# Shared expert blocks set between own ones, two-pass layer norms and router weights as the stationary side, in a two-part transformer kernel

## The chip, the cores and the metric

The kernel runs on one core of a Trainium2 chip. All its data is float32 in HBM. The metric is the device time of one execution in microseconds (us). TensorE (PE) multiplies matrices out of SBUF into the eight banks of PSUM, VectorE (DVE) and ScalarE (ACT) move and change data, GpSimd (POOL) issues the indirect transfers, and SyncE (SP) issues the large loads.

## What is computed

One call computes two blocks of two layers each on x of 256 tokens by 1024 features. The first block is attention, a layer norm, a mixture of experts and a layer norm again; the second is a chain of SwiGLU, mLSTM and Mamba sublayers, which the change doesn't touch. The parts that matter:

```python
def first_block(...):
    alpha = (2.0 * DEPTH) ** 0.25
    for l in range(DEPTH):                       # DEPTH = 2
        h = _mixing(x, ...)
        x = _layernorm(alpha * x + h, ln1_g[l], ln1_b[l])
        m = _hier_moe(x, w_group[l], b_group[l], w_expert[l], b_expert[l], w1[l], w3[l], w2[l])
        x = _layernorm(alpha * x + m, ln2_g[l], ln2_b[l])

def _layernorm(x, g, b):
    mu, var = mean(x), mean(square(x - mu))
    return (x - mu) * rsqrt(var + LN_EPS) * g + b

# _hier_moe: 16 experts (4 groups of 4), the best 2 of the best group for every token
g_logits = x @ w_group + b_group
e_logits = x @ w_expert + b_expert
# for each expert e and its tokens xb:
h = silu(xb @ w1[e]) * (xb @ w3[e])              # w1, w3: 1024 x 512
y = h @ w2[e]                                    # w2: 512 x 1024
```

## The kernel before

The two layers of the first block run in a hardware loop. In each, `first_layer_tensor`, `first_layer_scalar`, `first_layer_vector`, `expert_sync` and `over_pool` hold the work of the five engines in program order; semaphores tie them together.

**Expert blocks.** The 512 pairs of token and expert are set into blocks of 64 rows. Each of the 16 experts has one block of its own, an "own" block, whose expert is known when the kernel is built. Seven more blocks, "over" or shared ones, take what an expert has beyond 64 rows; which expert such a block belongs to is known only at run time. The order is written out in `SEQUENCE`: own 0, over 0, own 1, own 2, over 1, own 3, and so on, and at the end own 12, over 6, own 13, own 14, own 15: 23 blocks.

A block has three steps on PE: `up` (64 tokens by w1 and w3, L1112 for an own block and L1125 for an over block), `turn` (two transposes of the hidden values, L1133) and `down` (by w2, L1157). PE's program for block i is: up(i+1), down(i), turn(i+1). Between up and turn, ACT takes the SiLU (L1190) and DVE multiplies (L1243); between turn and down DVE copies (L1247); after down ACT copies the result (L1198) and stores it to `ybuf` in HBM.

**Weights of own blocks.** They come in units of 2 MiB, two transfers of 1024 KB each: unit 3e is the first half of w1 and w3 of expert e, 3e+1 the second half, 3e+2 is w2. There are four places for them (`fixed_w`), so unit u takes the place of unit u-4. SP issues the units strictly in order (`expert_sync`, L1036 and L1040), and before unit u it waits until PE has used unit u-4:

```python
if (u - 4) % 3 == 0:
    sp.wait_ge(first_half_used, t.fixed.at((u - 4) // 3 + 1))
elif (u - 4) % 3 == 1:
    sp.wait_ge(up_done, t.block.at(i + 1))
else:
    sp.wait_ge(down_done, t.block.at(i + 2))
```

So the first unit of expert f+2 (unit 3f+6) takes the place of unit 3f+2, the w2 of expert f, and is issued when down(f) has ended.

**Weights of over blocks.** They come in six chunks of 1 MiB a block, four for up and two for down, by indirect transfers that POOL issues (`over_pool`, L1067). A chunk whose block has no expert has all its rows out of bounds, and the transfer moves nothing. There are three places (`over_w`): chunk n is issued when PE has used chunk n-3.

**Around the blocks.** `route_tensor` transposes X (L609) and multiplies it, as the stationary side, with the 20 router columns in three products (L440 to L442 under `product`), 2 token tiles by 8 feature blocks. `route_scalar` makes Xh, the high part of X; DVE takes Xl = X - Xh (L1805). `route_vector` then picks the experts and places in a chain of some hundred small instructions; its last part (L1896 to L1912) finds the rows of the over blocks' weights. `expert_vector` makes the pick matrices (L1219, L1222), PE gathers the tokens with them (L1093), and the blocks begin. `layer_norm_vector` normalizes in three passes over Y; the gain and the shift rows are spread over all partitions by PE (`row_tensor`, L646) into the same two banks, 6 and 7, one after the other.

Of the kernel before, what the change touches and what calls it, by code (L numbers as in the profile page):

```python
# [21 lines left out]
P = 128  # L22
# [7 lines left out]
class Tally:  # L30
# [13 lines left out]
    def add(self, n=1):  # L44
# [4 lines left out]
           "act_step", "dve_step", "head", "group", "gathered", "block", "even", "odd", "fixed", "chunk", "ada")  # L49


class Tallies:


    def __init__(self):
# [5 lines left out]
        self.ada = Tally()  # L61
# [3 lines left out]
                    self.gathered, self.block, self.even, self.odd, self.fixed, self.chunk, self.ada)  # L65
# [93 lines left out]
def build(nc, A, out):  # L159
# [19 lines left out]
    with ctx:  # L179
# [67 lines left out]
        moe_y = temp[:, 2048:3072].rearrange("p (a n) -> p a n", n=512)  # L247
        y_rows = [proj_all[:, 2048 * k:2048 * (k + 1)].rearrange("p (t n) -> p t n", t=NT) for k in range(2)]
# [116 lines left out]
        y_moved = sem("y_moved")  # L365
        y_stored = [sem(f"y_stored{k}") for k in range(2)]
# [9 lines left out]
        N_BLOCKS = len(SEQUENCE)  # L376
        GROUPS = (0, 2, 1)
        ybuf = nc.dram_tensor("ybuf", (N_BLOCKS * 64, D), F32, kind="Internal").ap()
        MOE = (3, 12, 23, 12, 11, 16, 42, 5)
        LAYER = (60, 24, 13, 7, 7, 14, 4, 0, 0, 6, 13, 21, 20) + MOE  # L380
        SYNC_LAYER = (60, 24, 13, 0, 0, 0, 0, 0, 0, 0, 0, 0, 0) + MOE
        END_STEPS = 100
# [259 lines left out]
        def row_tensor(pe, t, layer, r):  # L642
            pe.wait_ge(row_used, t.row.at(1))
            pe.wait_ge(y_used, t.y.at(0, 2) + 2)
            for h in range(2):
                last = nc.tensor.matmul(ps[:, 6 + h, :],  # L646
                                        ident[:, r:r + 1].to_broadcast([P, P]),
                                        rows[:, layer, h * 512:(h + 1) * 512], start=True, stop=True)
            last.then_inc(row_ready, 1)
            t.add(row=1)  # L650

        ROW = ps[:, 6:8, :].rearrange("p b n -> p (b n)")
# [43 lines left out]
        def layer_norm_vector(dve, t):  # L696
# [21 lines left out]
            for tt in range(NT):  # L718
                last = nc.vector.tensor_tensor(X[:, tt, :], Y[:, tt, :], ROW, ALU.add)
# [9 lines left out]
        def layer_norm_tensor(pe, t, layer, g):  # L729
            row_tensor(pe, t, layer, g)  # L730
            row_tensor(pe, t, layer, g + 1)
            t.add(dve_step=2, act_step=1)
# [282 lines left out]
        def expert_sync(sp, t, l):  # L1015
# [4 lines left out]
            for u in range(3 * E):  # L1020
# [4 lines left out]
                elif u > 3:  # L1025
                    i = SEQUENCE.index((True, (u - 4) // 3))
# [15 lines left out]
            t.add(group=3, gathered=12, block=N_BLOCKS, even=12, odd=11, chunk=6 * N_OVER, ada=5)  # L1042

        def over_pool(pool, l):
# [3 lines left out]

            pool.wait_ge(over_rows, l + 1)
            for o in range(N_OVER):  # L1050
                for c in range(6):
# [4 lines left out]
                    if n >= 3:  # L1056
                        o_, c_ = (n - 3) // 6, (n - 3) % 6
                        l_, o_ = o_ // N_OVER, o_ % N_OVER
                        i = l_ * N_BLOCKS + SEQUENCE.index((False, o_))
                        if c_ == 3:  # L1060
                            pool.wait_ge(up_done, i + 1)
                        elif c_ == 5:
                            pool.wait_ge(down_done, i + 2)
                        else:
                            pool.wait_ge(over_used, 4 * (l_ * N_OVER + o_) + min(c_, 3) + 1)
# [4 lines left out]
            pool.wait_ge(y_stored[0], 32 * 12 * (l + 1))  # L1070
            pool.wait_ge(y_stored[1], 32 * 11 * (l + 1))
# [6 lines left out]
        def expert_tensor(pe, t):  # L1078
# [21 lines left out]
            def up(i, fixed, chunk):  # L1100
                mine, x = SEQUENCE[i]
                out = ps[:, i % 2, :]
                columns = XG[x // 8 if mine else 2][:, :, (x % 8) * 64:(x % 8 + 1) * 64]
                if mine:
                    for a in range(2):
                        u = 3 * fixed + a
                        pe.wait_ge(fixed_ready[u % 4], t.fixed.at(0, 96, 4) + 32 * (u // 4 + 1))
                        w = fixed_w[u % 4]
                        for j in range(4 * a, 4 * a + 4):
                            for hf in range(2):  # L1110
                                c = (j % 4) * 512 + hf * 256
                                last = nc.tensor.matmul(out[64 * hf:64 * hf + 64, :], columns[:, j, :],  # L1112
# [1569 lines left out]
```

## Time and profile before

| what | value |
| --- | --- |
| median of 3 runs | 3035.82 us (3026.95 to 3036.16) |
| the profiled execution's own time | 3032.8 us |
| its span, first to last instruction | 3031.0 us |
| mean granted TensorE clock | 0.856 of full speed |
| PE busy | 2428.1 us, 80% of the span |
| expert blocks of layer 0 | 411.9 to 729.7 us |
| expert blocks of layer 1 | 1158.8 to 1480.3 us |

A "granted clock" of 1.00 is TensorE at 2.4 GHz, 0.50 at 1.2 GHz; a stretch that holds both has a value between them. Times inside the profile are us from the span's start.

### The profile page before, as it was taken

What the parts mean: (1) busy time and instruction counts of PE and PEld (TensorE: products, weight loads), DVE (VectorE), ACT (ScalarE), POOL (GpSimd) and SP (SyncE); (2) the same over time, 40 slices, a digit from 0 to 9 for tenths busy, and PEclk for the clock granted to TensorE, in tenths of its full rate; (3) what the DMA queues carried; (4) which work ended last, traced back from release to release, by engine and by line L of the source; (5) the groups of instructions that cost most, each with busy time, mean ns of one, the idle gap of its engine ahead of it and who ended that gap; (6) DMA issues with size and microseconds to landing.
All of it is one profiled execution on the core that took longest, in us unless ns stands there. A gap on an engine that the chain in (4) does not pass through costs nothing.

```text
span 3031.0 us, 30225 instructions
## 1 busy us (share of the span) xinstructions
PE 2428.1 (80%) x11346; PEld 1659.7 (55%) x11346; DVE 1223.2 (40%) x1674; ACT 841.0 (28%) x1039; POOL 126.1 (4%) x138
## 2 busy tenths in 40 slices
PE   6886688885888568888489976689989877788797
PEld 5653543331755344333168764468768767656686
DVE  3535420001444451000255553355555546554555
ACT  3324210001332311000033332343343333323433
POOL 4000011110000000111000000000000000000000
PEclk9878689997888769999789986789989988658899
DMA  8657248886456526888535432045445443202453
GB/s 196 203 179 259 87 159 333 322 332 250 142 199 221 197 111 238 348 323 324 227 111 184 162 125 70 28 135 184 139 139 181 138 139 100 70 0 84 136 183 111
DMA packets 216514, 535.54 MB, mean 177 GB/s; under 512 B 24226, under 2 KB 63954, under 8 KB 190912
## 3 DMA queue, kind: packets, MB, share of 16 engines
q1 hardware_dynamic: 193584, 507.74, 47.3%
q0 software_dynamic: 14880, 12.90, 1.7%
q10 hardware_dynamic: 7920, 13.18, 1.2%
q8 instruction: 79, 1.29, 0.2%
q14 instruction: 51, 0.42, 0.0%
HBM read 602.42 MB, written 13.11 MB: 203 GB/s over the span
## 4 chain that ended last, share of the span: by engine, by line
PE 70%; DVE 11%; DMA 8%; ACT 4%; issue 3%; DVEq 3%; ACTq 0%; SPq 0%; POOLq 0%; POOL 0%
PE ps L440 14%; PE ps L441 13%; PE ps L442 13%; PE ps L1112 8%; PE ps L1157 6%; DMA moe_w<-in_w,over_row 4%; PE ps L1125 3%; DMA ring<-in_ada_w 2%; DVE w_lo L418 2%; PE ps L874 2%; PE ps L1093 1%; ACT w_hi L411 1%; PE ps L609 1%; PE ps L2348 1%; PE ps L1461 1%
## 5 line engine op out<-in xcount | busy, mean ns | idle before, releaser
L418 DVE TENSOR_TENSOR w_lo<-ring,w_hi 128x2048 fp32r<-128x2048 f32 (+4 forms) x232 | 502.1, 2169 | 602.4 <-ACT w_hi L411 598.3
L411 ACT CAST w_hi<-ring 128x2048 fp32r<-128x2048 f32 (+4 forms) x232 | 418.1, 1807 | 692.0 <-PE ps L442 662.0
L440 PE MATMUL ps<-w_hi,XTh 128*128 128x512 f32 (+5 forms) x1248 | 481.9, 386 | 20.3 <-DVE XTl L632 11.8
L441 PE MATMUL ps<-w_lo,XTh 128*128 128x512 f32 (+5 forms) x1248 | 477.8, 383 | 0.0
L442 PE MATMUL ps<-w_hi,XTl 128*128 128x512 f32 (+5 forms) x1248 | 477.3, 382 | 0.0
L440 PEld LDWEIGHTS ps<-w_hi,XTh 128*128 128x128 f32 x1248 | 242.2, 194 | 69.5 <-DVE XTl L632 10.8
L442 PEld LDWEIGHTS ps<-w_hi,XTl 128*128 128x128 f32 x1248 | 241.8, 194 | 45.4
L441 PEld LDWEIGHTS ps<-w_lo,XTh 128*128 128x128 f32 x1248 | 242.8, 195 | 43.0
L1243 DVE TENSOR_TENSOR feat<-feat,ps 128x256 f32<-128x256 f32 x46 | 19.4, 421 | 446.4 <-ACT feat L1190 446.4
L440 PE MATMUL ps<-w_hi,hTh 128*128 128x512 f32 x352 | 139.2, 396 | 11.2 <-DVE hTl L822 10.4
L1190 ACT ACTIVATE feat<-ps 128x256 f32<-128x256 f32 x46 | 17.6, 383 | 440.5 <-PE ps L1112 239.7
L1125 PE MATMUL ps<-moe_w,wide 128*64 128x256 f32 x448 | 78.4, 511 | 75.5 <-DMA moe_w<-in_w,over_row 75.5
L442 PE MATMUL ps<-w_hi,hTl 128*128 128x512 f32 x352 | 138.1, 392 | 0.0
L441 PE MATMUL ps<-w_lo,hTh 128*128 128x512 f32 x352 | 138.0, 392 | 0.0
L874 PE MATMUL ps<-ring,mid 128*32 128x512 f32 x576 | 95.1, 701 | 42.9 <-DMA ring<-in_ada_w 32.5
L1112 PE MATMUL ps<-moe_w,feat 128*64 128x512 f32 x384 | 90.5, 622 | 16.3 <-DMA moe_w<-in_w 16.3
L1157 PE MATMUL ps<-moe_w,feat 128*64 128x512 f32 x384 | 97.5, 654 | 0.0
L1125 PEld LDWEIGHTS ps<-moe_w,wide 128*64 128x64 f32 x448 | 38.8, 180 | 105.6 <-DMA moe_w<-in_w,over_row 81.9
L609 PE MATMUL ps<-ident,Y 128*128 128x128 f32 x96 | 23.6, 428 | 80.1 <-DVEq L2044 60.8
L1112 PE MATMUL ps<-moe_w,proj 128*64 128x512 f32 x384 | 85.7, 595 | 1.9 <-DVE feat L1230 1.9
L609 PE MATMUL ps<-ident,wide 128*128 128x128 f32 x80 | 19.6, 427 | 82.8 <-DVEq L1734 42.0
L835 DVE SCALAR_TENSOR_TENSOR Y<-ps,Y 128x512 f32<-128x512 f32 x96 | 66.0, 688 | 48.7 <-PE ps L442 48.7
(434 smaller groups left out, 3427.5 us busy)
## 6 DMA issues: line engine op xcount, KB each, us to landing
moe_w<-in_w SPq DMA_DIRECT2D x144, 1024.0 KB, 9.8
ring<-in_ffn_w SPq DMA_DIRECT2D x128, 1024.0 KB, 5.1
ring<-in_ada_w SPq DMA_DIRECT2D x72, 1024.0 KB, 6.8
proj<-in_w SPq DMA_DIRECT2D x48, 1024.0 KB
ring<-in_w_in SPq DMA_DIRECT2D x32, 948.0 KB, 5.1
ring<-in_mb_w_in SPq DMA_DIRECT2D x20, 1024.0 KB, 5.4
ring<-in_ml_w_in SPq DMA_DIRECT2D x12, 1024.0 KB, 5.1
ybuf<-temp ACTq DMA_DIRECT2D x92, 128.0 KB, 7.0
```

The source lines that it names most:

```text
L411: nc.scalar.copy(w_hi[:, i, 0:n], ring[:, j, 0:n]).then_inc(hi_ready, 1)
L418: nc.vector.tensor_tensor(w_lo[:, i, 0:n], ring[:, j, 0:n], w_hi[:, i, 0:n].bitcast(F32), ALU.subtract).then_inc(raw_used, 1)
L440: nc.tensor.matmul(out, sh, mh, start=start, stop=False)
L441: nc.tensor.matmul(out, sh, ml, start=False, stop=False)
L442: return nc.tensor.matmul(out, sl, mh, start=False, stop=stop)
L609: last = nc.tensor.transpose(ps[:, 4 + g % 2, c:c + P], src, ident[:, :])
L835: nc.vector.scalar_tensor_tensor(yy, ps[:, 6 + tt, :], weight(tt), yy, ALU.mult, ALU.add).then_inc(y_used, 1)
L874: done_ = nc.tensor.matmul(ps[32 * j:32 * j + 32, 7, :], c_wide[:, feature, at_column:at_column + 32], piece[:, q, :], start=start, stop=stop)
L1093: last = nc.tensor.matmul(ps[:, 2 + j % 2, 0:n], x[:, tt, j, :], pick[:, g % 2, tt, 0:n], start=(tt == 0 and x is Xh), stop=(tt == NT - 1 ...
L1112: last = nc.tensor.matmul(out[64 * hf:64 * hf + 64, :], columns[:, j, :], w[:, :, c:c + 256], start=(j == 0), stop=(j == KD - 1))
L1125: last = nc.tensor.matmul(ps[64 * hf:64 * hf + 64, bank, m * 256:(m + 1) * 256], columns[:, j, :], w[:, c:c + 256], start=(j == 0), stop=( ...
L1157: last = nc.tensor.matmul(ps[64 * nh:64 * nh + 64, 6 + i % 2, :], hT[:, q, hf * 64:(hf + 1) * 64], w[:, c:c + 512], start=(hf == 0 and q = ...
```

## The change

Four edits. (1) Over blocks no longer stand in the order as blocks of their own. PE's program for own block f is now: first half of up(f+1), an over chunk's work, second half of up(f+1), another, down(f), another, turn(f+1), so that one over block is spread over two own blocks. Over blocks have their own banks, buffers and semaphores. SP's waits name own blocks alone; the four places for units of 2 MiB and the three for chunks stay. (2) A layer norm takes two passes, and the shift row gets banks 4 and 5. (3) The router's weights are the stationary side; the result of 20 by 256 is copied by DVE and turned back by PE. Xl moves from DVE to POOL, and POOL copies the next layer's router weights into the first place. (4) The part of the route that finds the over blocks' rows moves behind the first two pick matrices.

```diff
-        SEQUENCE = []
-        for i in range(N_OVER):
-            SEQUENCE += [(True, 2 * i), (False, i), (True, 2 * i + 1)]
-        SEQUENCE += [(True, 14), (True, 15)]
+        N_BLOCKS = E + N_OVER
...
-        def row_tensor(pe, t, layer, r):
-            pe.wait_ge(row_used, t.row.at(1))
-            pe.wait_ge(y_used, t.y.at(0, 2) + 2)
+        def row_tensor(pe, t, layer, r, bank):
+            if bank == 6:
+                pe.wait_ge(row_used, t.row.at(1))
+                pe.wait_ge(y_used, t.y.at(0, 2) + 2)
...
+            dve.wait_ge(row_ready, t.row.at(2))
+            for tt in range(NT):
+                last = nc.vector.scalar_tensor_tensor(Y[:, tt, :], Y[:, tt, :], mv[:, tt, 0:1], LN_GAIN,
+                                                      ALU.subtract, ALU.mult)
+            last.then_inc(row_used, 1)
+            dve.drain()
             dve.wait_ge(act_did, t.act_step.at())
             for tt in range(NT):
-                nc.vector.tensor_scalar(Y[:, tt, :], Y[:, tt, :], mv[:, tt, 0:1], rs[:, 2, tt:tt + 1],
-                                        ALU.subtract, ALU.mult)
-            dve.drain()
-            dve.wait_ge(row_ready, t.row.at(1))
-            for tt in range(NT):
-                last = nc.vector.tensor_tensor(Y[:, tt, :], Y[:, tt, :], ROW, ALU.mult)
-            last.then_inc(row_used, 1)
-            dve.drain()
-            dve.wait_ge(row_ready, t.row.at(2))
-            for tt in range(NT):
-                last = nc.vector.tensor_tensor(X[:, tt, :], Y[:, tt, :], ROW, ALU.add)
+                last = nc.vector.scalar_tensor_tensor(X[:, tt, :], Y[:, tt, :], rs[:, 2, tt:tt + 1], LN_SHIFT,
+                                                      ALU.mult, ALU.add)
...
     expert_sync:
                     if (u - 4) % 3 == 0:
                         sp.wait_ge(first_half_used, t.fixed.at((u - 4) // 3 + 1))
                     elif (u - 4) % 3 == 1:
-                        sp.wait_ge(up_done, t.block.at(i + 1))
+                        sp.wait_ge(up_done, t.fixed.at((u - 4) // 3 + 1))
                     else:
-                        sp.wait_ge(down_done, t.block.at(i + 2))
+                        sp.wait_ge(down_done, t.fixed.at((u - 4) // 3 + 2))
...
     over_pool:
+            pool.wait_ge(xh_ready, l + 1)
+            for tt in range(NT):
+                last = nc.gpsimd.tensor_tensor(Xl[:, tt, :, :], X[:, tt, :].rearrange("p (f j) -> p j f", j=KD),
+                                               Xh[:, tt, :, :].bitcast(F32), ALU.subtract)
+            last.then_inc(xl_ready, 1)
             pool.wait_ge(over_rows, l + 1)
+            if l + 1 < L:
+                nc.gpsimd.tensor_copy(wr_h[:, 0, :, :], wr_h[:, l + 1, :, :].bitcast(F32))
+                nc.gpsimd.tensor_copy(wr_l[:, 0, :, :], wr_l[:, l + 1, :, :].bitcast(F32)).then_inc(params_ready, 1)
...
+                        pool.wait_ge(over_used, n - 2)
...
     expert_tensor:
+            up(0, 0)
+            up(0, 1)
             turn(0)
-            for i in range(N_BLOCKS):
-                if i + 1 < N_BLOCKS:
-                    up(i + 1, fixed[i + 1], chunk[i + 1])
-                down(i, fixed[i], chunk[i])
-                if i + 1 < N_BLOCKS:
-                    turn(i + 1)
+            for f in range(E):
+                o = f // 2
+                shared, opens = o < N_OVER, f % 2 == 0
+                if f + 1 < E:
+                    up(f + 1, 0)
+                if shared:
+                    over_up(o, 0 if opens else 3)
+                if f + 1 < E:
+                    up(f + 1, 1)
+                if shared and opens:
+                    over_up(o, 1)
+                elif shared:
+                    over_turn(o)
+                down(f)
+                if shared and opens:
+                    over_up(o, 2)
+                elif shared:
+                    over_down(o, 0)
+                if f + 1 < E:
+                    turn(f + 1)
+                if shared and not opens:
+                    over_down(o, 1)
...
+            def over_up(o, c):
+                n = 6 * o + c
+                pe.wait_ge(over_ready[n % 3], t.chunk.at(n + 3, 16, 3))
+                columns = XG[2][:, :, o * 64:(o + 1) * 64]
+                m, a = c % 2, c // 2
+                for j in range(4 * a, 4 * a + 4):
+                    for hf in range(2):
+                        at_ = (j % 4) * 512 + hf * 256
+                        last = nc.tensor.matmul(ps[64 * hf:64 * hf + 64, 2 + m, 0:256], columns[:, j, :],
+                                                over_w[n % 3][:, at_:at_ + 256], start=(j == 0), stop=(j == KD - 1))
+                last.then_inc(over_used, 1)
...
     expert_vector:
             choose_slots(0)
             choose_slots(1)
+            over_vector(dve, t, l)
             move(0)
...
     route_tensor:
             x_transpose_tensor(pe, t, X)
+            pe.wait_ge(params_ready, t.block.at(N_BLOCKS, per=N_BLOCKS))
+            for b in range(KD):
+                last = product(ps[0:20, 0, 0:S], (wr_h[:, 0, b, :], wr_l[:, 0, b, :]), (XTh[:, b, :], XTl[:, b, :]),
+                               start=(b == 0), stop=(b == KD - 1))
+            last.then_inc(pe_did, 1)
+            pe.wait_ge(dve_did, t.dve_step.at(1))
             for tt in range(NT):
-                for b in range(KD):
-                    last = product(ps[:, tt, 0:20], x_lhs(b, tt), (wr_h[:, l, b, :], wr_l[:, l, b, :]),
-                                   start=(b == 0), stop=(b == KD - 1))
+                last = nc.tensor.matmul(ps[:, 1, 20 * tt:20 * tt + 20], rowT[0:20, 1, tt * P:(tt + 1) * P],
+                                        ident[0:20, 0:20], start=True, stop=True)
```

## Rows read from the trace of the kernel before

**Rows 1.** Page, part 4: shares of the chain that ended last, by line

```profile
PE ps L440 14%; PE ps L441 13%; PE ps L442 13%; PE ps L1112 8%; PE ps L1157 6%; DMA moe_w<-in_w,over_row 4%; PE ps L1125 3%; DMA ring<-in_ada_w 2%; DVE w_lo L418 2%; PE ps L874 2%; PE ps L1093 1%; ACT w_hi L411 1%; PE ps L609 1%; PE ps L2348 1%; PE ps L1461 1%
```

**Rows 2.** Windows of both expert stages: length, busy PE, PEld, DVE, ACT, POOL, clock, DMA

```profile
411.90:729.70 317.80, 271.77 (x1374) 106.57 (x1374) 20.38 (x47) 21.70 (x45) 40.01 (x40) 0.91 0.81 316
1158.80:1480.30 321.50, 272.64 (x1374) 106.95 (x1374) 20.32 (x47) 21.70 (x45) 40.02 (x40) 0.91 0.83 325
```

**Rows 3.** Chain in order of time, layer 0, around the second over block: start, us, what

```profile
420.46 1.90 PE ps L1125 x16
...
450.54 7.02 PE ps L1112 x32
...
461.42 1.90 PE ps L1125 x16
...
464.10 7.46 DMA moe_w<-in_w,over_row
...
471.61 3.32 PE ps L1125 x16
...
478.80 7.02 PE ps L1112 x32
```

**Rows 4.** The same chain at the last own blocks, layer 0 and layer 1

```profile
699.97 3.46 PE ps L1157 x16
...
712.29 9.32 PE ps L1112 x32
...
725.99 3.68 PE ps L1157 x16
...
1450.86 3.46 PE ps L1157 x16
...
1462.60 9.60 PE ps L1112 x32
```

**Rows 5.** Timeline of SP's queue: issues of units, start and length of issuing

```profile
439.39 0.82 SPq L1036 DMA_DIRECT2D moe_w<-in_w  x2
...
703.58 2.22 SPq L1036 DMA_DIRECT2D moe_w<-in_w  x4
```

**Rows 6.** Windows: length, busy PE, PEld, DVE, ACT, POOL, clock, DMA share, GB/s

```profile
461.40:466.80 5.40, 5.35 (x49) 3.31 (x48) 0.42 (x1) 0.29 (x1) 1.97 (x2) 1.00 0.84 293
466.80:471.60 4.80, 0.00 (x0) 0.00 (x0) 0.00 (x0) 0.00 (x0) 1.02 (x2) 0.94 1.03 420
471.60:474.80 3.20, 3.19 (x18) 1.89 (x20) 0.00 (x0) 0.00 (x0) 0.00 (x0) 0.56 1.04 425
...
712.30:716.70 4.40, 4.40 (x12) 1.30 (x14) 0.00 (x0) 0.00 (x0) 0.00 (x0) 0.50 1.02 426
```

**Rows 7.** DMA queues from 411 to 704 us: packets, MB, share

```profile
q0 software_dynamic: 5760, 0.02, 1.1%
```

**Rows 8.** Timeline of the layer norm behind the experts, and a DVE pass reading PSUM

```profile
752.11 0.17 DVE L705 TENSOR_SCALAR rs<-mv 128x2 f32<-128x2 f32 x1
...
764.19 1.65 PE L609 MATMUL ps<-ident,X 128*128 128x128 f32 x8 [2.57 <-DVEq L722]
...
1523.32 1.22 DVE L2022 SCALAR_TENSOR_TENSOR temp<-temp,ps 128x1024 f32<-128x1024 f32 x1 [1.36 <-PE ps L2003]
```

**Rows 9.** Timeline of the route in layer 0, and POOL's own subtraction at the start

```profile
52.57 0.87 POOL L2584 TENSOR_TENSOR wr_l<-temp,wr_h 128x320 fp32r<-128x320 f32 x1 [1.41 <-issue]
...
356.39 0.38 PE L440 MATMUL ps<-wr_h,XTh 128*128 x1 [1.49 <-DVE XTl L632]
...
366.94 0.20 DVE L1809 TENSOR_TENSOR small<-ps,b_router 128x40 f32<-128x40 f32 x1 [3.56 <-PE ps L442]
...
379.89 0.27 DVE L1896 TENSOR_TENSOR kv<-kv,route 128x112 f32<-128x112 f32 x1
...
382.51 0.88 DVE L1219 TENSOR_SCALAR pick<-kv,route 128x512 fp32r<-128x512 f32 x2
```

More of the change, by code:

```diff
@@ L48 @@
 TALLIES = ("raw", "piece", "proj", "tr_act", "tr_dve", "turn", "row", "y", "mlp", "pe_step",
-           "act_step", "dve_step", "head", "group", "gathered", "block", "even", "odd", "fixed", "chunk", "ada")
+           "act_step", "dve_step", "head", "group", "gathered", "block", "even", "odd", "fixed", "chunk", "ada", "over")
 class Tallies:
@@ L64, in __init__ @@
                     self.y, self.mlp, self.pe_step, self.act_step, self.dve_step, self.head, self.group,
-                    self.gathered, self.block, self.even, self.odd, self.fixed, self.chunk, self.ada)
+                    self.gathered, self.block, self.even, self.odd, self.fixed, self.chunk, self.ada, self.over)
         self.ahead = 0
@@ L1041, in expert_sync @@
             t.add(fixed=E)
-            t.add(group=3, gathered=12, block=N_BLOCKS, even=12, odd=11, chunk=6 * N_OVER, ada=5)
+            t.add(group=3, gathered=12, block=N_BLOCKS, even=8, odd=8, chunk=6 * N_OVER, ada=5, over=N_OVER)
         def over_pool(pool, l):
@@ L1165, in expert_tensor @@
-            fixed = [sum(m for m, _ in SEQUENCE[:i]) for i in range(N_BLOCKS)]
-            chunk = [6 * sum(not m for m, _ in SEQUENCE[:i]) for i in range(N_BLOCKS)]
-            up(0, fixed[0], chunk[0])
-            turn(0)
-            for i in range(N_BLOCKS):
-                if i + 1 < N_BLOCKS:
-                    up(i + 1, fixed[i + 1], chunk[i + 1])
-                down(i, fixed[i], chunk[i])
-                if i + 1 < N_BLOCKS:
-                    turn(i + 1)
-            t.add(block=N_BLOCKS, even=12, odd=11, fixed=E, chunk=6 * N_OVER)
@@ L1178, in expert_scalar @@
+            t.add(block=N_BLOCKS, even=8, odd=8, fixed=E, chunk=6 * N_OVER, over=N_OVER)
+            pe.wait_ge(y_moved, t.fixed.at())
+            pe.wait_ge(over_y_moved, t.over.at())
         def expert_scalar(act, t):
@@ new lines, in store @@
+            def store(f):
+                act.wait_ge(down_done, t.fixed.at(f + 2))
+                if f >= 2:
+                    act.wait_ge(y_stored[f % 2], (t.even if f % 2 == 0 else t.odd).at(f // 2, 32))
+                nc.scalar.copy(moe_y[:, f % 2, :], ps[:, 6 + f % 2, :]).then_inc(y_moved, 1)
+                act.wait_ge(y_moved, t.fixed.at(f + 1))
+                for nh in range(2):
+                    act.dma_start(ybuf[64 * f:64 * f + 64, nh * 512:(nh + 1) * 512],
+                                  moe_y[64 * nh:64 * nh + 64, f % 2, :]).then_inc(y_stored[f % 2], 16)
@@ L1200, in store @@
                 for nh in range(2):
                     act.dma_start(ybuf[r:r + 64, nh * 512:(nh + 1) * 512],
[L1202 removed]
+                                  over_y[64 * nh:64 * nh + 64, :]).then_inc(over_stored, 16)
             silu(0)
[L1205 to L1209 removed]
@@ L1211, in expert_vector @@
-        def expert_vector(dve, t, first, second):
+            for f in range(E):
+                closes = f % 2 == 1 and f // 2 < N_OVER
+                if closes:
+                    over_silu_(f // 2)
+                if f + 1 < E:
+                    silu(f + 1)
+                store(f)
+                if closes:
+                    over_store(f // 2)
+            t.add(block=N_BLOCKS, even=8, odd=8, fixed=E, chunk=6 * N_OVER, over=N_OVER)
+        def expert_vector(dve, t, l, first, second):
```

251 lines of the change are left out of this document (128 added, 123 removed).

## The prediction

> **What bounds the kernel now.** I read the page first, for the chain's shares by line [rows 1]. The three product lines of the dense layers hold 40% of it and the change doesn't touch them. The expert stages do count: their matmuls (L1112, L1157, L1125) and a wait for indirect chunks, 4%, stand in the chain. The windows of the two stages then give their lengths, 317.8 and 321.5 us, with PE busy 272 us in each and DVE and ACT near 20 [rows 2]. So PE is nearly the bound, and some 46 us of a stage are PE waiting.
>
> The chain in order of time shows where [rows 3]. An own block takes 461.42 - 450.54 = 10.88 us: up 7.02, down 3.46 [rows 4], turn 0.40. An over block works on three chunks (5.40 us, 1.8 each, [rows 6]) and then stands: its fourth chunk can be issued only when the first is used, and takes 7.46 us to land. From 466.8 to 471.6 PE does nothing. There are seven such waits a stage.
>
> There is another wait, once a stage [rows 4, 5]. Down of block 13 ends at 699.97 + 3.46 = 703.43, SP issues the first unit of block 15 at 703.58, and up(15) starts at 712.29: 8.86 us after the end of down. In layer 1 it is 1462.60 - 1454.32 = 8.28. This is the place where three own blocks stand in a row. Everywhere else an over block or another up lies between: the unit issued at 439.39 is needed at 450.54, 11.2 us later, and nobody waits [rows 3, 5]. So the over blocks, costly as they are, give the four places time to fill.
>
> Each wait costs more than its idle time, as the granted clock shows [rows 6]. It is 1.00 before the wait, a mean of 0.56 just after the gather wait, 0.50 from 712.3 to 716.7, which is the 1.2 GHz level, after an engine that had done nothing. The up behind that wait takes 9.32 us and in layer 1 9.60, where 7.02 is usual [rows 3, 4]: 2.3 and 2.6 lost, 2.44 in the mean.
>
> **Edit 1, the order of blocks.** What goes: the seven gather waits. A chunk now has at least two own pieces and other chunks between its issue and its use, from 11 us (two halves of up, down or chunk work, turn) upwards, against 7.46. The gathers carry almost no bytes (0.02 MB in 5760 packets, [rows 7]), so they take no bandwidth either.
>
> What comes: up(f+2) needs unit 3f+6, which takes the place of the w2 of block f and is issued behind down(f). SP goes strictly in order, and the four places have not become more. In the new program the work between down(f) and up(f+2) is one chunk and a turn for even f (1.8 + 0.4), and two down chunks and a turn for odd f (1.7 + 0.4 + 1.7; a down chunk is half of 3.46). The unit needs 8.57 us from the end of down to the first matmul (mean of 8.86 and 8.28). So PE idles 6.4 us behind even blocks and 4.8 behind odd ones, at every f from 0 to 13: 14 gaps a stage where there were one of them and seven gather waits. Behind SP's waiting unit stand the next two, whose places are already free; they are issued in a burst with it, as at 703.58, and the second half of up(15) ran on without a wait there, so I add nothing for them. The idle time of 4.8 before the gather wait ended was enough to lower the clock, so both kinds of gap lose the 2.44.
>
> The sum for a stage. To the start of the second block's work 420.46 - 411.90 = 8.56. Then the pieces between a gap's end and the end of the next down: even f 7.02 + 2 x 1.8 + 3.46 = 14.08; odd f 7.02 + 1.8 + 0.40 + 3.46 = 12.68; f = 14, without an over block, 10.48. That is 14.08 for f = 0, 6 x 14.08 = 84.5, 7 x 12.68 = 88.8, and 10.5. The gaps: 14 x (8.57 + 2.44) = 154.1. The last down ends 729.67 - 725.07 = 4.6 behind the one before it [rows 4]. Together 365.1 us, against 317.8 and 321.5 [rows 2]: +47.3 and +43.6, in all **+90.9**. Do transfers allow it? 45 units of 2.10 MB are 94 MB, at the 420 GB/s of [rows 6] 225 us: they do.
>
> One rule is to be weighed here. The row shows 420 GB/s while PE waits [rows 6], so 5.0 us of the gap is the transfer of a unit. The Trainium skill (SBUF — State Buffer, section "Summary: rules for kernel authors") says to reckon HBM to SBUF with about 358 GB/s; an estimate from that page is 5.9 us a unit, 0.9 more in each of 28 gaps, and 3107 us in place of the sum below. The trace disagrees with it, with one core at work.
>
> **Edit 2, the norms.** From the end of the variance at 752.28 to the first transpose at 764.19 pass 11.9 us: ACT's root, three passes, and in the last but one place PE's 3.4 us for the shift row, which must wait for the gain row's banks [rows 8]. Now the first pass runs beside the root, the shift row is ready, and four instructions are left, at 1.22 each (a pass of 1024 columns with PSUM and a per-row scalar, [rows 8]) 4.9, with drains 5.1. Saved 6.8, for four norms **-27.2**. DVE is on the path there: the norms of layer 0 and 1 all end in a transpose that waits for them. If the shift row were late again, 3.4 of each 6.8 would be lost (-13.6 in all); more than 7.1 can't be had.
>
> **Edit 3, the router.** From 356.39 to 366.94, 10.55 us, go 48 products at 0.22 [rows 9]. Now 24, with 256 moving columns in place of 20. No row shows that shape. At the same 0.22 they take 5.2; to it come DVE's copy, two small transposes and two hops, which I put at 1.3 by the small instructions of 0.2 to 0.4 of [rows 9]. Saved 4.0, twice: **-8.1**. At the other clock level the 24 cost half, 2.6 less a layer; at twice the 0.22 nothing is saved. I take the middle, since the stretch ran beside small work.
>
> Xl on POOL: 0.87 for 320 columns [rows 9], so 1024 columns 2.8, twice 5.6, perhaps 11 with the strided read. It starts when Xh is done, at 359, and the gather needs it at 382: hidden. If it were not free of DVE, DVE's small instructions behind it would be late. The row of POOL can't show that, because DVE does nothing then. The Trainium skill (SBUF — State Buffer, section "SBUF: two separate sides") speaks against the move: a DVE instruction with two SBUF inputs and a GpSimd one that reads SBUF exclude each other for a whole instruction. An estimate by that page is that DVE waits out what is left of POOL's two, some 5 us a layer, and the sum would be 10 higher; no run here shows it. POOL's copies of router weights wait behind the route and before the first chunk; their reader is a layer away.
>
> **Edit 4, the late part of the route.** 382.51 - 379.89 = 2.6 us leave the path to the first pick matrix [rows 9], **-5.2** for two layers. They now stand before DVE's first move of gathered tokens, of which PE's program can run ahead by two of its groups, so I expect nothing back; at worst all of it. The first chunks are issued 5 us later; they are used 30 us later.
>
> **Sum.** 3032.8 + 90.9 - 27.2 - 8.1 - 5.2 = 3083.2, against the profiled execution's own time, which is 3.0 below the median of the runs and inside their spread of 9.2. I forecast **3083 us**, slower by 1.6%.
>
> **The rivals.**
> *The clock holds.* The gaps come, but at 4.8 and 6.4 us with much work between them they don't lower the clock. Then 28 x 2.44 = 68.3 go and the time is 3015: faster. Against it: behind both kinds of wait of before the rows show the clock fallen [rows 6]. It decides from a loss below 2.44 - 50.4/28 = 0.64 us a gap.
> *No gap.* Loads are there in time after all, and the interleaving does what it looks like: PE runs through. A stage is then 8.56 + 7 x (14.08 + 2.2) + 7 x (12.68 + 3.8) + 10.5 + 3.9 = 252.3 (3.9 is the last turn and down), which saves 65.5 + 69.2, and the time is 2858. For it: the gather waits do go. Against it: the order of SP's waits and the one place of before with this adjacency, which waited in both layers.
> *Dearer gaps.* Bursts of 6.3 MB, two stores a block and gathers meet in every gap, and in layer 1 whole chunks where an over block is in use; at 1.5 us more a gap +42, 3125. The spread of 8.28 to 8.86 with a store beside it speaks for less.
>
> **How the numbers follow.** Chances: forecast 0.74, clock holds 0.09, no gap 0.07, dearer gaps 0.10. The range 3030 to 3115 leaves out "no gap", most of "clock holds" and the upper half of "dearer gaps", 0.18; its low end also takes a loss of half the 2.44 together with gaps of the lower 8.28 (-34 and -8), its high end the bounds of router and norms (0 and -13.6 in place of -8.1 and -27.2, together +22). Within 0.3% (9 us) is about what a measurement can't tell from no change. Slower 0.80, same 0.05, faster 0.15.
>
> **What would show it.** Stages of some 365 us; before L1112's first half a wait of 4.8 and 6.4 us in turn for moe_w or proj from in_w, 14 times; no wait of L1125 for over_row; a clock near 0.75 in the stage; 5.1 us from variance to transpose; the first DVE step of the route 6.5 us behind the first product. I am wrong if unit 3f+6 is issued before down(f) ends, or lands well within 8 us.

## The result, and the profile after

The changed kernel takes **3082.81 us** (median of 4 runs, 3078.37 to 3084.34) against 3032.70 of the kernel before, measured beside it (3026.95 to 3036.16). The ratio is 1.0165, 95% interval 1.0143 to 1.0186: slower by 1.65%. The profiled execution has an own time of 3078.37 and a span of 3076.6 us. The forecast was 3083.

In the page's part 4 the two new kinds of wait, for `moe_w` and for `proj` from `in_w`, stand where the gather wait stood in [rows 1]. Shares of the chain by line, changed kernel:

```profile
PE ps L444 13%; PE ps L445 13%; PE ps L446 13%; PE ps L1111 9%; DMA moe_w<-in_w 6%; PE ps L1134 4%; PE ps L1147 2%; DMA ring<-in_ada_w 2%; DVE w_lo L422 2%; DMA proj<-in_w 2%; PE ps L877 2%; PE ps L1096 2%; ACT w_hi L415 1%; PE ps L2422 1%; PE ps L1528 1%
```

L1111 is up of an own block, L1134 its down, L1147 up of an over block. Windows of the changed kernel: both expert stages, then one gap, what PE does behind it, and the same behind a later gap (columns as in [rows 6]):

```profile
399.40:760.10 360.70, 279.69 (x1374) 104.96 (x1374) 19.74 (x47) 21.76 (x46) 40.01 (x40) 0.88 0.71 278
1170.80:1533.80 363.00, 281.90 (x1374) 105.45 (x1374) 19.73 (x47) 21.73 (x46) 40.02 (x40) 0.86 0.73 288
421.90:430.20 8.30, 2.11 (x18) 1.17 (x14) 0.42 (x1) 0.58 (x1) 1.00 (x1) 0.90 0.88 320
430.20:434.80 4.60, 4.56 (x12) 1.46 (x14) 0.00 (x0) 0.00 (x0) 0.00 (x0) 0.50 1.02 426
550.50:554.50 4.00, 4.00 (x12) 1.32 (x14) 0.00 (x0) 0.00 (x0) 0.00 (x0) 0.61 1.04 418
```

The stages are longer by 43 and 41.5 us than in [rows 2], with the same 1374 matmuls, and the DMA share fell from 0.81 and 0.83 to 0.71 and 0.73. PE stands for 81 us in each, where 46 and 49 were usual [rows 2], and its busy time for the same matmuls is 8 to 9 us longer. In the gap (third row) PE is busy 2.1 of 8.3 us, and behind it the clock is 0.50, the 1.2 GHz level, after an engine that had stood for 6.2 us. Behind the later gap it is 0.61, a mean of both levels.

The chain in order of time, changed kernel, layer 0, from the down of block 0 on:

```profile
418.42 3.46 PE ps L1134 x16
...
422.02 0.33 SPq L1038
...
422.45 7.75 DMA moe_w<-in_w
...
430.24 6.17 PE ps L1111 x16
436.41 1.73 PE ps L1147 x16
438.13 3.43 PE ps L1111 x16
441.57 0.44 PE ps L1156 x2
442.00 3.61 PE ps L1134 x16
...
445.76 0.33 SPq L1038
...
446.19 10.00 DMA moe_w<-in_w
...
456.24 5.12 PE ps L1111 x16
```

Down ends at 421.88, SP issues the unit that takes the place of its w2, the unit lands, and up starts at 430.24, 8.36 us after down. Its first half takes 6.17 us where 3.43 is usual. Then it repeats with a gap of 10.6. This is the place of [rows 4], now behind every own block.

PE's waits in the changed kernel between 380 and 790 us (total, times, longest) have no line for L1147 and `over_row`; what stands instead:

```profile
PE ps L1111 <- DMA moe_w<-in_w: 65.3, 12, 6.7
...
PE ps L1111 <- DMA proj<-in_w: 14.1, 3, 4.8
```

Fourteen of these fifteen waits, 78.5 us, are the gaps: 6.1 to 6.7 us behind the downs of even blocks and 4.4 to 4.8 behind those of odd ones (6.6 in the gap of 10.6). The fifteenth, 0.79 us, is a second half of up, that of the last block, which waits for the second unit of the burst.

### The profile page after: what moved, and what is told of

Same layout as the page of the kernel before. It is cut to its first block, busy times and chain, and to the rows that moved or that the text cites. A ratio compares the mean times of both kernels' runs of the same rounds, so it can differ in the third digit from the quotient of the medians.

```text
span 3076.6 us, 30029 instructions
## 1 busy us (share of the span) xinstructions
PE 2421.9 (79%) x11306; PEld 1639.5 (53%) x11306; DVE 1217.4 (40%) x1664; ACT 841.1 (27%) x1039; POOL 136.9 (4%) x144
## 4 chain that ended last, share of the span: by engine, by line
PE 67%; DMA 12%; DVE 11%; ACT 4%; DVEq 3%; issue 3%; SPq 1%; ACTq 0%; POOL 0%; POOLq 0%
PE ps L444 13%; PE ps L445 13%; PE ps L446 13%; PE ps L1111 9%; DMA moe_w<-in_w 6%; PE ps L1134 4%; PE ps L1147 2%; DMA ring<-in_ada_w 2%; DVE w_lo L422 2%; DMA proj<-in_w 2%; PE ps L877 2%; PE ps L1096 2%; ACT w_hi L415 1%; PE ps L2422 1%; PE ps L1528 1%
## 5 line engine op out<-in xcount | busy, mean ns | idle before, releaser
L444 PE MATMUL ps<-w_hi,XTh 128*128 128x512 f32 (+5 forms) x1248 | 481.3, 386 | 20.4 <-DVE XTl L636 11.9
L1111 PE MATMUL ps<-moe_w,feat 128*64 128x512 f32 x384 | 110.1, 728 | 69.2 <-DMA moe_w<-in_w 69.2
L1111 PE MATMUL ps<-moe_w,proj 128*64 128x512 f32 x384 | 105.9, 705 | 62.3 <-DMA moe_w<-in_w 60.3
L1111 PEld LDWEIGHTS ps<-moe_w,feat 128*64 128x64 f32 x384 | 31.5, 168 | 136.3 <-DMA moe_w<-in_w 76.1
L1111 PEld LDWEIGHTS ps<-moe_w,proj 128*64 128x64 f32 x384 | 30.8, 163 | 126.7 <-DMA moe_w<-in_w 66.1
L1134 PE MATMUL ps<-moe_w,feat 128*64 128x512 f32 x384 | 86.8, 594 | 0.0
```

The lines of the kernel that those rows point to most:

```text
L444: nc.tensor.matmul(out, sh, mh, start=start, stop=False)
L1111: last = nc.tensor.matmul(ps[64 * hf:64 * hf + 64, f % 2, :], columns[:, j, :], w[:, :, c:c + 256], start=(j == 0), stop=(j == KD - 1))
L1134: last = nc.tensor.matmul(ps[64 * nh:64 * nh + 64, 6 + f % 2, :], hT[:, q, hf * 64:(hf + 1) * 64], fixed_w[u % 4][:, hf, c:c + 512], start ...
```

## The experiments

The ratios below are against runs of the kernel before on the same chip, 3034.38 us for the first four and 3034.61 for the last four. The changed kernel was not run again on these chips; differences from it are taken from its 3082.81 us and are uncertain by some 2 us for that reason. By the ratios they are 217 in place of 215 us, 37 in place of 35, and 190 in place of 188.

**The order of the blocks alone.** Kernel before, with edit 1 only: route and norms stay. The core of it against the kernel before; the new order of PE, and DVE's and ACT's parts that belong to it, are those of the change's diff:

```diff
-        SEQUENCE = []
-        for i in range(N_OVER):
-            SEQUENCE += [(True, 2 * i), (False, i), (True, 2 * i + 1)]
-        SEQUENCE += [(True, 14), (True, 15)]
-        N_BLOCKS = len(SEQUENCE)
+        N_BLOCKS = E + N_OVER
...
-                        sp.wait_ge(down_done, t.block.at(i + 2))
+                        sp.wait_ge(down_done, t.fixed.at((u - 4) // 3 + 2))
```

> The kernel before with edit 1 alone (over blocks set between own ones), norms, router and route as they were. Theory (14 gaps a stage, each the landing of a unit issued behind down(f), plus slow restart): the two expert stages grow by the 84 us that the changed kernel's trace shows (42.8 in layer 0, 41.5 in layer 1), and nothing else moves: about 3033 + 84 = 3117 us. Rival (part of the loss comes from edits 2 to 4, for instance from the longer stall of DVE's small instructions beside POOL): less than 3117, down to 3083.

Measured: 3123.40 us, ratio 1.0293 (1.0272 to 1.0315), +89.0 against the forecast term of 90.9. The 3117 expected for this run, from the stages of the changed kernel, was 6 too low; nothing speaks for the rival, by which it would have been less. The stage of layer 0 is 360.5 us as in the changed kernel, that of layer 1 370.7, 8 more. The chain there shows where (order of time, this experiment's kernel):

```profile
1203.31 11.80 DMA moe_w<-in_w
...
1215.16 3.65 PE ps L1104 x16
```

The next wait in that chain, from 1224.57, is 12.54. The first units of layer 1 come later than 8 us here; in the changed kernel the waits at this place are 9.47 and 10.81. So the size of the opening waits differs with what lies ahead of the stage; what makes these loads late was not taken apart.

**The rest alone.** Kernel before, with edits 2 to 4 and its own 23 blocks in their own order. One line of each edit against the kernel before:

```diff
-                last = nc.vector.tensor_tensor(X[:, tt, :], Y[:, tt, :], ROW, ALU.add)
+                last = nc.vector.scalar_tensor_tensor(X[:, tt, :], Y[:, tt, :], rs[:, 2, tt:tt + 1], LN_SHIFT,
+                                                      ALU.mult, ALU.add)
...
+                last = product(ps[0:20, 0, 0:S], (wr_h[:, 0, b, :], wr_l[:, 0, b, :]), (XTh[:, b, :], XTl[:, b, :]),
+                               start=(b == 0), stop=(b == KD - 1))
...
+            over_vector(dve, t, l)
```

> The kernel before with edits 2, 3 and 4 alone, the order of the 23 blocks as it was. Theory: the norms give 27, the router 8 less the DVE instructions that wait for POOL (3.8 us a layer in the changed kernel's trace), the late part of the route 5: about 3033 - 34 = 2999 us, and the expert stages stay at 318 and 321 us. Rival (the parts overlap or are given back at the start of the expert stage, where the first units and chunks land): under 20 us gained, above 3013.

Measured: 2993.90 us, ratio 0.9866 (0.9844 to 0.9888), -40.5. The forecast for edits 2 to 4 was 27.2 + 8.1 + 5.2 = 40.5 as well, but that it fits so closely is luck. This run was expected at 2999, a gain of 34, with the stages unchanged; they came to 315.4 and 318.1 us in its trace, 2.4 and 3.4 shorter than before, which no term of the forecast has. The two halves of the change together, 89.0 - 40.5 = +48.5, give the +50.1 of the whole within the intervals, each some 6 us. In the traces they do touch each other: the stage of layer 1 is 8 us longer without edits 2 to 4.

**Units loaded in order of use.** The changed kernel, in which w2 of block f is no longer loaded ahead of the up units of block f+1 but behind them. The four places are taken in that order, so unit v always takes the place of unit v-4, as before.

```diff
+        UNITS = [(0, 0), (0, 1)]
+        for f in range(1, E):
+            UNITS += [(f, 0), (f, 1), (f - 1, 2)]
+        UNITS += [(E - 1, 2)]
...
-            for u in range(3 * E):
-                e, k = u // 3, u % 3
+            for v, (e, k) in enumerate(UNITS):
...
-                    if (u - 4) % 3 == 0:
-                        sp.wait_ge(first_half_used, t.fixed.at((u - 4) // 3 + 1))
+                    f, part = UNITS[v - 4]
+                    if part == 0:
+                        sp.wait_ge(first_half_used, t.fixed.at(f + 1))
```

> The changed kernel, but SP loads the units in the order in which PE uses them: both halves of up(f+1), then the w2 of block f. Unit v still takes the place of unit v-4 and there are still four places, but the first unit of block f+2 now takes the place of the w2 of block f-1, free one whole own block earlier. Theory (the gaps come from that one dependence): no wait for units, no slow restart, a stage of about 254 us in place of 361 and 363: 3083 - 216 = 2867 us, up to 2885 if the transfers at 420 GB/s, 96% of PE's pace, make short waits. Rival (the interleaving itself is costly, or bandwidth is the bound at the 278 GB/s of the changed stage): waits stay, above 3030 us.

Measured: **2867.64 us**, ratio 0.9452 (0.9431 to 0.9473), 215 us below the changed kernel. Windows of both stages, and the chain behind the first ups, in this kernel (L1115 up, L1151 over up, L1138 down):

```profile
401.10:653.70 252.60, 251.03 (x1374) 100.57 (x1374) 19.78 (x47) 21.70 (x46) 40.02 (x40) 1.00 0.98 397
1063.60:1321.60 258.00, 253.02 (x1374) 101.17 (x1374) 19.72 (x47) 21.69 (x45) 40.03 (x40) 0.99 0.99 405
```

```profile
415.00 3.43 PE ps L1115 x16
418.44 1.73 PE ps L1151 x16
420.16 3.43 PE ps L1138 x16
423.60 1.73 PE ps L1151 x16
425.32 0.44 PE ps L1122 x2
425.76 3.58 PE ps L1115 x16
```

PE is busy 251 of 252.6 us, at a clock of 1.00, and no load stands in the chain of this stage. The 252.6 and 258.0 us stand beside the 252.3 that the rival "no gap" had: the interleaving as such is sound, and the order in which the units are loaded is what it failed on. The time is the 2867 expected. What remains is near another bound: the DMA share is 0.98 and 0.99, and the stage of layer 1, where PE stands 5 us, has one wait for a load in its chain.

**Matmuls in the gaps.** The changed kernel, and behind each down of a shared f 12 or 9 matmuls (even or odd f) whose result nobody uses, from data that doesn't change, into the part of PSUM that the next up but one overwrites. Each makes two records in the trace. They add work and leave none out.

```diff
+                if shared:
+                    for _ in range(12 if opens else 9):
+                        nc.tensor.matmul(ps[:, f % 2, 0:256], ident[:, :], cum[:, 0, :],
+                                         start=True, stop=True)
```

> The changed kernel with idle multiplications in every gap: behind each own block that shares with an over block, 12 (even f) or 9 (odd f) matmuls of ident by 256 columns into the bank that up(f+2) will overwrite; their result is used by nobody. At 0.43 us each they take 5.2 and 3.9 us of gaps of 6.2 and 4.6. Theory (the slow restart is TensorE's clock, lowered by the idle time): the clock stays at 1.00, the first half of up takes 3.5 and not 5.3 to 6.2 us, 2.0 us less at 28 gaps: about 3083 - 56 = 3027 us. Rival (the restart is slow for another reason, such as transfers landing beside it): the halves stay slow and the time is 3083 or more.

Measured: 3047.42 us, ratio 1.0041 (1.0022 to 1.0061): 35.4 below the changed kernel, against the 56 expected. Windows (one stage, one gap, what follows it) and, from the timeline, the first and the second half of a later up:

```profile
401.60:742.90 341.30, 319.69 (x1668) 153.10 (x1668) 19.77 (x47) 21.69 (x45) 40.02 (x40) 1.00 0.75 294
424.20:432.40 8.20, 7.25 (x42) 5.53 (x38) 0.42 (x1) 0.53 (x1) 1.00 (x1) 1.00 0.86 317
432.50:436.10 3.60, 3.59 (x18) 1.30 (x20) 0.00 (x0) 0.00 (x0) 0.00 (x0) 1.00 1.03 428
```

```profile
543.84 3.65 PE L1111 MATMUL ps<-moe_w,proj 128*64 128x512 f32 x16 [0.20 <-DMA moe_w<-in_w]
...
551.04 3.65 PE L1111 MATMUL ps<-moe_w,proj 128*64 128x512 f32 x16 [1.82 <-DMA moe_w<-in_w]
```

The gap is about as long as before, and full; the clock stays at 1.00 (2.4 GHz) and the first half takes 3.65 us in place of 5.1 to 6.2. That is so behind 27 of the 28 gaps. The one left, the first of layer 1, is 12.9 us long; the added matmuls don't fill it, PE stands for 5.6 us, the clock behind it is 0.50 and the half takes 6.67:

```profile
1190.90:1197.00 6.10, 6.03 (x15) 1.71 (x17) 0.00 (x0) 0.00 (x0) 0.00 (x0) 0.50 1.01 427
```

So the lowered clock is the cause of the slow restart, shown by its removal. The price of it is another matter. Now the second halves wait for the second unit of the burst: the one at 551.04 for 1.82 us, which the chain has as a wait of 13.86 us behind its issue, and sixteen in the two stages together for 13.7 us, the longest 2.6. Each takes 3.65 us in place of 3.43 behind its wait, 3.5 more, and the gaps are 0.1 longer each. In the changed kernel the slow first half covers most of that landing (1.1 us of such waits in both stages). So the clock's net price there is 35 us of the kernel, not 56.

**Xl back on DVE.** The changed kernel, with the subtraction taken from POOL and set ahead of the route on DVE.

```diff
-            pool.wait_ge(xh_ready, l + 1)
-            for tt in range(NT):
-                last = nc.gpsimd.tensor_tensor(Xl[:, tt, :, :], X[:, tt, :].rearrange("p (f j) -> p j f", j=KD),
-                                               Xh[:, tt, :, :].bitcast(F32), ALU.subtract)
-            last.then_inc(xl_ready, 1)
...
+            dve.wait_ge(xh_ready, t.block.at(N_BLOCKS, per=N_BLOCKS))
+            for tt in range(NT):
+                last = TT(Xl[:, tt, :, :], X[:, tt, :].rearrange("p (f j) -> p j f", j=KD),
+                          Xh[:, tt, :, :].bitcast(F32), ALU.subtract)
+            last.then_inc(xl_ready, 1)
```

> The changed kernel with Xl back on DVE, before the copy of the router's result. In the changed kernel two small DVE instructions of the route take 1.39 and 2.73 us in place of 0.17 while POOL subtracts. Theory (they wait for POOL's instruction to end, 3.8 us a layer): with POOL idle they take 0.17 again, DVE's own two subtractions of 2.0 us put 4.1 on the path instead, and the time stays within 2 us of the changed kernel's 3083. Rival (those two are slow for another reason, such as the landing of data): they stay slow and the 4.1 come on top, 3091 us.

Measured: 3083.93 us, ratio 1.0162 (1.0145 to 1.0179), the same as the changed kernel. From the timelines of layer 0, the changed kernel first, this one behind:

```profile
351.24 0.41 DVE L1876 COPY rowT<-ps 20x256 f32<-20x256 f32 x1 [3.10 <-PE ps L446]
351.50 5.65 POOL L1053 TENSOR_TENSOR Xl<-X,Xh 128x1024 fp32r<-128x1024 f32 x2 [299.01 <-ACT Xh L1841]
...
352.47 0.20 DVE L1878 TENSOR_TENSOR small<-ps,b_router 128x40 f32<-128x40 f32 x1 [0.81 <-PE ps L1826]
...
352.98 1.39 DVE L1866 TENSOR_TENSOR small<-small 128x8 f32<-128x8 f32 x1
354.44 2.73 DVE L1868 TENSOR_TENSOR small<-small,rank 128x8 f32<-128x8 f32 x1
```

```profile
353.74 3.98 DVE L1872 TENSOR_TENSOR Xl<-X,Xh 128x1024 fp32r<-128x1024 f32 x2 [3.13 <-ACT Xh L1836]
...
357.64 0.40 DVE L1876 COPY rowT<-ps 20x256 f32<-20x256 f32 x1
...
359.59 0.17 DVE L1861 TENSOR_TENSOR small<-small 128x8 f32<-128x8 f32 x1
359.83 0.17 DVE L1863 TENSOR_TENSOR small<-small,rank 128x8 f32<-128x8 f32 x1
```

Two instructions on 8 columns take 1.39 and 2.73 us while POOL's two subtractions run, and the second ends at 357.17, within 0.03 us of POOL's end at 357.15. They take 0.17 each when POOL is quiet: 3.8 us a layer lost on DVE, on the path. On DVE the subtraction itself costs 3.98. From the first product to the second instruction behind these two pass 9.2 us with the one place and 9.6 and 9.9 with the other, which is why the time is the same.

**Down before the second half of up.** The changed kernel with its old load order, but PE does up(f+1, 0), down(f), up(f+1, 1), so half an up more lies between the down that frees the place and the up that needs it. DVE's multiply for block f+1 moves behind down in step (not shown).

```diff
                 if shared:
                     over_up(o, 0 if opens else 3)
-                if f + 1 < E:
-                    up(f + 1, 1)
+                down(f)
                 if shared and opens:
                     over_up(o, 1)
                 elif shared:
                     over_turn(o)
-                down(f)
+                if f + 1 < E:
+                    up(f + 1, 1)
```

> The changed kernel with down(f) set ahead of the second half of up(f+1), the loads in their old order. Between the end of down(f), which frees the place, and the first half of up(f+2) then lie 7.3 us (even f) or 7.7 us (odd f) of work in place of 2.2 and 3.8. Theory (what counts is the distance from release to need against 8.4 us of landing): gaps of about 1 us, the clock stays at 1.00 in most, a stage of 262 to 268 us, about 2890 us. Rival (SP's strict order or the bursts are the cause): the second half of up waits for the second unit of a burst instead and less than half of the 216 us of the use-order kernel is gained, above 2975.

Measured: 2894.63 us, ratio 0.9535 (0.9519 to 0.9551), 188 below the changed kernel; expected were about 2890. The stages take 264.3 and 271.3 us. The chain of this kernel at one of the seven pairs of blocks:

```profile
551.51 3.46 PE ps L1134 x16
...
555.55 7.99 DMA moe_w<-in_w
...
563.59 3.65 PE ps L1111 x16
```

The same 8.6 us pass from the end of down to the first half of the next but one up. Now the second half of an up and two or three pieces of the over block lie in them, so that the waits for `moe_w` of PE and its weight loads are at most 1.9 us in layer 0 (the first gap of layer 1 still has 5.9), and the half behind them takes 3.65, no longer 5 to 6. The rival, that SP's strict order of issue is itself the cause, would have left the time above 2975: the issues are as strict here.

**Order of use in the kernel before.** The kernel before with only its loads in order of use, in the same manner.

```diff
+        UNITS = [(0, 0), (0, 1)]
+        for i in range(N_BLOCKS):
+            UNITS += [(f, k) for mine, f in SEQUENCE[i + 1:i + 2] if mine for k in (0, 1)]
+            UNITS += [(f, 2) for mine, f in SEQUENCE[i:i + 1] if mine]
```

> The kernel before with its own order of blocks, but the units loaded in the order of their use. Theory: only the one wait of each stage at three own blocks in a row goes, 8.2 us of idle time and 2.4 of slow restart; the seven gather waits stay: 3034 - 21 = 3013 us, stages of 307 and 311. Rival (the order of the loads alone gives what the use-order kernel gained, the interleaving nothing): stages near 255, below 2930.

Measured: 3014.02 us, ratio 0.9929 (0.9912 to 0.9945), -20.6; expected were 3013. The chain of this kernel, at the last over block and the own blocks behind it (L1128 over, L1115 up, L1160 down):

```profile
667.00 7.48 DMA moe_w<-in_w,over_row
...
674.52 3.68 PE ps L1128 x16
...
683.27 7.02 PE ps L1115 x32
...
694.16 7.02 PE ps L1115 x32
```

The gather wait shown, 7.48, is the last of seven, and all seven stay (7.4 to 8.6 in the chain of layer 0). The place of three own blocks in a row has no wait any more and the up behind it takes 7.02 instead of 9.32 [rows 4]. Both parts are needed for the 2867: the interleaving removes the gather waits, the load order the unit waits.

**Xl shared out.** The kernel with units in order of use, and Xh made one tile at a time, Xl's first tile on POOL, its second on DVE between the copy of `rowT` and the sum.

```diff
-            nc.scalar.copy(Xh[:, :, :, :], X[:, :, :].rearrange("p t (f j) -> p t j f", j=KD)).then_inc(xh_ready, 1)
+            for tt in range(NT):
+                nc.scalar.copy(Xh[:, tt, :, :], X[:, tt, :].rearrange("p (f j) -> p j f", j=KD)).then_inc(xh_ready, 1)
...
+            TT(Xl[:, 1, :, :], X[:, 1, :].rearrange("p (f j) -> p j f", j=KD),
+               Xh[:, 1, :, :].bitcast(F32), ALU.subtract).then_inc(xl_ready, 1)
```

> The use-order kernel with Xh made one token tile at a time, the first tile's Xl on POOL and the second's on DVE between its copy of the router's result and the sum that waits for PE. Theory (DVE waits for what is left of POOL's instructions): POOL's one instruction starts 2 us earlier and ends when DVE needs the port, the route is 2 us shorter a layer: 2868 - 4 = 2864 us by the traces, which the runs can hardly tell. Rival: no shorter route, 2868 or more.

Measured: 2866.57 us (2863.68 to 2872.34), ratio 0.9449 (0.9431 to 0.9467). The runs don't tell it from the 2867.64 of the version without it, as was expected of a gain of 4 us. The trace does show the gain: from the first product to the second instruction behind those two of 8 columns pass 7.2 us in layer 0 and 7.1 in layer 1, in place of 9.2 and 9.1 with units in order of use alone. DVE's tile takes 2.72 us, begun while POOL's 3.03 ran, and the small instructions behind take 0.17.

```profile
350.55 3.03 POOL L1057 TENSOR_TENSOR Xl<-X,Xh 128x1024 fp32r<-128x1024 f32 x1 [296.88 <-ACT Xh L1846]
...
352.63 2.72 DVE L1883 TENSOR_TENSOR Xl<-X,Xh 128x1024 fp32r<-128x1024 f32 x1
```

## Why the prediction was right, point by point

**What bounds the stage, and where the new waits stand: right.** Unit 3f+6 is issued when down(f) ends, in each of the 14 places (422.02 after 421.88, 445.76 after 445.61), and PE waits for it. That it takes the old order of loads together with the new order of work, and that the interleaving alone is not the cause, is shown by the run that changes only the loads (-215 us) and by the one that changes only when down comes (-188).

**The gap of 8.57 us: right.** From the end of down to the first half of up it measured 8.7 in the mean over the 28: 26 of them 8.2 to 8.9, and two longer, 10.6 in layer 0 and 11.4 at the opening of layer 1. The forecast's idle time of 6.4 and 4.8 in turn, 78.4 us for 14, stands beside the 78.5 us of waits in layer 0. "Dearer gaps", 1.5 us more in each, did not come.

**The slow restart of 2.44 us: the mechanism right, the term a little too large.** A first half behind a gap takes 5.6 us in the mean (5.1 to 6.2), 2.2 more than the 3.43 of one in a running stream. 28 x 0.26 = 7 us of the forecast are too much. Why it is less than in [rows 4] no run shows.

**The stages: +84.3 for +90.9.** Besides those 7 us, the pieces of work between gaps were set too long: without the slow restart an even one takes 13.8 us where the forecast had 14.08, an odd one 12.6 for 12.68 (a half of up is 3.43 and not 3.51, a chunk 1.73 and not 1.8), 5 us in all. The other way go the gaps, 28 x 0.12 = 3, an opening wait of 1.4 in layer 1, and 1.1 for second units. Together that is -7 - 5 + 3 + 1.4 + 1.1 = -6.5, against -6.6.

**"I add nothing" for the second and third unit of the burst: right but for 1.1 us in this kernel, for a reason it had not named.** The slow first half gave them time. With the clock held, a second half waits up to 2.6 us, and for this and the smaller reasons above 21 of the 56 us come back. The rival "the clock holds" would therefore have been some 3047, not 3015. Its turning point, a loss below 0.64 us a gap, was misplaced too: with the clock held the kernel was still slower than before (1.0022 to 1.0061).

**The sign "a clock near 0.75 in the stage": wrong.** The clock was 0.88 and 0.86. It doesn't follow from the forecast's own terms either: 14 halves of 5.6 us at half the clock in a stage of 361 us make about 0.89.

**The norms: right.** Changed kernel, timeline behind the experts:

```profile
783.56 0.17 DVE L711 TENSOR_SCALAR rs<-mv 128x2 f32<-128x2 f32 x1
783.68 2.47 DVE L715 SCALAR_TENSOR_TENSOR Y<-Y,mv,ps 128x1024 f32<-128x1024 f32 x2
...
786.24 2.47 DVE L721 SCALAR_TENSOR_TENSOR X<-Y,rs,ps 128x1024 f32<-128x1024 f32 x2
```

Two passes of 1.23 an instruction and PE's transpose at 788.89: 5.2 us from the end of the variance at 783.73, where 11.9 passed before [rows 8]; forecast 5.1. No pass waits for a row. The same stretch in the other norms gives 7.0, 7.0 and 7.1 us saved beside this one's 6.8: 27.9 us for the 27.2 forecast.

**The router: 2.6 us a layer saved of the forecast 4.0, with two parts wrong that cancel in part.** From the first product at 348.27 to DVE's sum at 352.47 pass 4.2 us, forecast 6.5, before 10.55. The reason is the clock. The 48 products of before had run at 0.50, and the 0.22 carried over from them is a time at that level; the 24 ran at 1.00 in both layers, the bound that the forecast had named and not chosen. Windows over the products of before, over those of the changed kernel, and over the same 24 in the run with Xl on DVE, where they ran at 0.50 in layer 0:

```profile
356.40:366.80 10.40, 10.40 (x48) 10.30 (x48) 4.00 (x2) 2.96 (x1) 0.00 (x0) 0.50 0.00 0
```

```profile
348.20:351.20 3.00, 2.93 (x24) 2.27 (x24) 0.00 (x0) 3.00 (x1) 0.00 (x0) 1.00 0.19 71
```

```profile
350.70:354.60 3.90, 3.87 (x19) 2.81 (x20) 0.86 (x1) 3.00 (x1) 0.00 (x0) 0.50 0.12 46
```

That is 0.22, 0.12 and 0.21 us a product. But the two small instructions above lose 3.8 of the 6.4 saved. Here the Trainium skill (SBUF — State Buffer, section "SBUF: two separate sides") spoke against the move, and the trace agrees: DVE's instructions with two SBUF inputs last until POOL's subtraction lets go, 1.39 and 2.73 us. The sum had left it out for want of a row; the 5 us a layer of the estimate by that page were nearer to the 3.8 than my nothing. The two parts hang together: in layer 1 of the run with edits 2 to 4 alone, the products ran at 0.57, the sum came after 6.1 us, and the small instructions lost only 2.0, so that up to the second instruction behind them passed 9.3 us, against 9.2 in layer 0. POOL's end sets the time, and faster products gain nothing ahead of it.

**The late part of the route: right.** The way to the first pick matrix is 2.6 us a layer shorter, as forecast. From there to the first block pass 0.8 us more than before in layer 0 and 0.1 in layer 1; how much of that is the moved part is not shown.

**The sum.** With the measured terms: +84.3 - 27.9 - 2 x 2.6 - 2 x 2.6 + 0.9 = +46.9, against +45.6 between the two profiled executions' own times; the stretch ahead of the first norm, which the change doesn't touch, alone differs by 1.5. The forecast sum was +50.4, 3.5 more than the terms measured. That the medians, 3032.70 and 3082.81, lie 50.1 apart and meet the forecast of 3083 to 0.2 us is luck, inside an interval of 43 to 56.

**The transfer rate.** The windows behind the gaps show 418 and 426 GB/s, as [rows 6] had it. The 358 of the Trainium skill (SBUF — State Buffer, section "Summary: rules for kernel authors"), with its 3107 us, is not what one core at work meets here.

## What to carry to other kernels

When work is interleaved, write down for every buffer place which use frees it and which load takes it, in the new order of work: the same four places made an up wait for its unit once a stage in one order of work and 14 times in another. Load in order of use first, before adding places or moving matmuls; that one edit turned +50 us into -167, and the same edit in the order of before was worth 21. A gap also costs its restart at the lower clock: price it from a row, and ask as well what the slow restart is covering. And write down the clock at which a row was taken before carrying its time over to a new shape.

## What was not expected of the hardware

- A DVE instruction on 8 columns took 1.39 and 2.73 us in place of 0.17 while POOL ran a subtraction of two SBUF operands (5.65 us for two of 128x1024). The reading from SBUF is what both have in common; the sum before them, with one input in PSUM, took its usual 0.20.
- With unused matmuls in the gap the granted clock stayed at 1.00 through 8.2 us in which PE was busy 7.25; with 2.1 us busy of 8.3 it was 0.50 behind the gap.
- In a burst of three units the first lands some 7.7 us behind its issue, the second 12.5 to 14.1 us behind its own (chains of the changed kernel and of the run with matmuls in the gaps), at 418 to 428 GB/s.
- Products with weights of 128x20 and 256 moving columns took 0.12 us each at a clock of 1.00 and 0.21 at 0.50. The latter is hardly less than the 0.22, at 0.50, of those with 128 columns of weights and 20 moving ones, and half as many are needed.
